# A decoder layer on eight cores: the projections of the own rows in column tiles of TensorE, in plain fp32

## The chip, the cores and the metric

The kernel runs on the 8 cores of one Trainium2 chip, with no exchange between them. The time is the device time of the slowest core, in microseconds (us). A stretch of "10 to 20" is counted from the first instruction of the profiled execution.

## The reference, cut to what matters

One decoder layer for 512 positions, width 1024, fp32. In outline:

```
h   = rms_norm(x, norm1_w)
u   = h @ w_in                      # q, k/v, gates, z, x/B/C, dt, ga, gb
a   = nsa_mixer(q, k..., v...)      # 16 heads x 64: compressed, selected, window
y   = ssd_mixer(z, xbc, dt)         # 32 heads x 64, then 2048 columns
m   = sigmoid(ga) * (a @ w_proj_a) + sigmoid(gb) * (y @ w_proj_b)
x1  = x + m @ w_out
h2  = rms_norm(x1, norm2_w)
v   = causal_depthwise_conv(h2 @ w_up)      # width 3, 5632 columns
out = x1 + (silu(v[:, :2816]) * v[:, 2816:]) @ w_down
```

Each core gives 64 positions of the output. The convolution of width 3 needs the 2 positions before them as well, so everything behind the mixers is computed for 66 rows, and the last product for 64.

## The kernel before, in words

Each core computes keys, values and the scan over the whole window of 512 positions (blocks KC, KS, KW, B, X), and all else for its last 66 rows only: Q, Z0, Z1, GA, GB (from `w_in`), PB0/PB1 and PA0/PA1 (`w_proj_b`, `w_proj_a`), OUT0/OUT1 (`w_out`), U0 to U5 (`w_up`) and DN (`w_down`). The weights are cut into 175 units of 512 KB (one, S, is smaller); for the 66-row blocks a unit is either one k-tile of 128 rows by 1024 columns or two k-tiles by 512 columns. SP loads the units in order into a ring `wraw` of 10 buffers, and into 4 more (`wraw_more`) from unit `MORE_FROM`, the third of OUT0. A buffer is loaded again when TensorE is through with what it held (`mm_done`).

For the 66 rows, the rows are the stationary operand and 512 columns of weights stream past. There are two ways of doing a unit:

- split (`products`, `three`): ScalarE rounds the weights to `w_high` (L1258), VectorE forms `w_low` (L1570), and TensorE adds three fp32r products, lines L889, L890, L891, for each 512 columns;
- plain (`plain`, L937): one fp32 matmul for each 512 columns, which shows as two records. Z0 and 3 units of Z1, 4 of GA, 4 of GB and 24 of U0 to U5 are done so. Both ways use up to 66 of 128 columns of the array.

DN (`down`, L957) is plain with 64 rows, and its two halves of 512 output columns go to partitions 0 to 63 and 64 to 127 of one PSUM bank, that is to the two 64-column tiles of the array.

The order of the work on every engine is written out by hand: `STEPS` is the list of unit steps, and `schedule` puts side jobs (attention: sc, tp, pv; scan: seg, st, yo, yd; transposes: yT, yaT, mT, x1T, uT) between the steps, moved by the tables `SHIFT` and the lags. In the last third, in order: the last X unit ends at 332.3; GA and GB with the end of attention and of the scan; PB0 and PB1 from 374.6; PA0, PA1, OUT0, OUT1, where a half of 512 columns is merged and transposed while the other half is still being multiplied; U0 to U5 from 431.5; DN from 503.7.

Of the kernel before, what the change touches and what calls it, by code (L numbers as in the profile page):

```python
# [19 lines left out]
F32 = mybir.dt.float32  # L20
F32R = mybir.dt.float32r
I32 = mybir.dt.int32
ALU = mybir.AluOpType
# [12 lines left out]
CN = M + 6  # L36
D = 1024
# [24 lines left out]
RAWS, MORE, HIGHS, LEAD = 10, 4, 5, 4  # L62
# [5 lines left out]
for _g in range(G):  # L68
    for _h in range(2):
# [4 lines left out]
               GB=("w_in", C_GB, KD), PA0=("w_proj_a", 0, KD), PA1=("w_proj_a", 512, KD), PB0=("w_proj_b", 0, 2 * KD), PB1=("w_proj_b", 512, 2 * KD),  # L74
               OUT0=("w_out", 0, KD), OUT1=("w_out", 512, KD), DN=("ffn_w_down", 0, FB))
UP = 5
for _b in range(UP + 1):
    OWN_SRC[f"U{_b}"] = ("ffn_w_up", 512 * _b, KD)
HALF = ("C", "PA0", "PA1", "PB0", "PB1", "OUT0", "OUT1", f"U{UP}")
BLOCKS = ("Z0", "KC0", "KC1", "S", "Q", "KS", "B0", "B1", "C", "X00", "X01", "X10", "Z1", "X11", "KW", "X20", "X21", "X30", "X31",  # L80
          "GA", "GB", "PB0", "PB1", "PA0", "PA1", "OUT0", "OUT1", "U0", "U1", "U2", "U3", "U4", "U5", "DN")
UNITS, BANKS, _pair = [], {}, 0
for _b in BLOCKS:
    if _b == "S":
        UNITS.append((_b, 0, KD, 80))
        continue
    if _b[:2] == "PB":
        if _b == "PB0":
            UNITS += [(f"PB{_h}", _k, 2, 512) for _ks in (range(0, 12, 2), range(12, 16, 2)) for _h in range(2) for _k in _ks]
        BANKS[_b] = (2 * _pair,)  # L90
        _pair = 1 - _pair
        continue
    if _b in WIN_COL:
        UNITS += [(_b, 4 * _q, 4, 256) for _q in range(2)]
    elif _b in KV_COL:
        UNITS += [(_b, 2 * _q, 2, 512) for _q in range(KD // 2)]
    elif _b in HALF:
        UNITS += [(_b, _k, 2, 512) for _k in range(0, OWN_SRC[_b][2], 2)]
    else:
        UNITS += [(_b, _k, 1, 1024) for _k in range(OWN_SRC[_b][2])]  # L100

    if _b in KV_COL:
        BANKS[_b] = (2 * _pair, 2 * _pair + 1, 2 - 2 * _pair, 3 - 2 * _pair)
    else:
        BANKS[_b] = (2 * _pair, 2 * _pair + 1)[:1 if _b in HALF else 2]
        _pair = 1 - _pair
# [3 lines left out]

CAND = [u for u, x in enumerate(UNITS) if x[0] in ("Z1", "GA", "GB") or x[0][0] in "UD" and not (x[0] == "DN" and x[1] == 0)]
EXTRA_PLAIN = (39, 40, 44, 61, 66, 67, 68, 70, 72, 73, 74, 109, 110, 114, 117, 119, 120, 123, 124, 127, 129, 131, 134,
               135, 137, 138, 140, 141, 142, 144, 147, 149, 150, 151, 152, 154, 155, 156, 157, 162, 165, 171)
EXTRA_PLAIN = tuple(sorted(set(EXTRA_PLAIN) | {u for u, x in enumerate(UNITS) if x[0] == "DN"}))
PLAIN = frozenset(u for u, x in enumerate(UNITS) if x[0] == "Z0") | frozenset(EXTRA_PLAIN)
# [4 lines left out]
MORE_FROM = FIRST["OUT0"] + 2  # L120
SLOT, BEFORE = [], []
_last = [None] * RAWS
for _u in range(len(UNITS)):
    if _u == MORE_FROM:
        _last += [None] * MORE
# [11 lines left out]
EARLY = FIRST["KC0"] + LEAD + 1  # L137
# [30 lines left out]
def end(block):  # L168
# [13 lines left out]
SHIFT = {  # L182
    ("CT",): -2,
    ("aT", 0): 4, ("aT", 1): 2, ("aT", 2): 1, ("aT", 3): 2, ("aT", 4): -1, ("aT", 5): -3,
    ("bias",): -4,
    ("cb", 0): -2,
    ("cmax",): -2,
    ("comp1", 0): 1,
    ("comp2",): -4,
    ("csc", 0): -1, ("csc", 1): -2,  # L190
    ("ctap", 1): -2, ("ctap", 2): -2,
    ("dt",): 3,
    ("dt_exp",): -1,
    ("dt_ln",): 2,
    ("early", 10): 2, ("early", 11): 3, ("early", 12): -1, ("early", 8): -1, ("early", 9): 3,
    ("evC",): 1,
    ("evG", "GB"): 3,
    ("evK", 0, 0): -2, ("evK", 0, 1): -1,
    ("evQ",): 2,
    ("evS",): 3,  # L200
    ("evU", 0): -1, ("evU", 1): 3, ("evU", 2): 4, ("evU", 3): -1, ("evU", 4): -1, ("evU", 5): -2,
    ("evX", "B", 0): 1, ("evX", "B", 2): 1, ("evX", "X0", 1): 1, ("evX", "X1", 1): 1, ("evX", "X1", 2): -2, ("evX",
    "X1", 3): -2, ("evX", "X2", 0): 2, ("evX", "X2", 1): 3, ("evX", "X2", 2): -1, ("evX", "X3", 0): 1, ("evX", "X3",
    2): 1,
    ("evZ", 0): 6, ("evZ", 1): 1,
    ("glu", 0): -2, ("glu", 1): -4, ("glu", 2): -2, ("glu", 3): 1, ("glu", 4): -3, ("glu", 5): -6,
    ("hT", 0): -1, ("hT", 1): 2,
    ("hidT",): -2,
    ("kT", 0, 1, 1): 3, ("kT", 1, 0, 0): -1, ("kT", 1, 0, 1): -2, ("kT", 1, 1, 1): -1,
    ("kcT",): 3,  # L210
    ("kn", 0, 0): 1, ("kn", 1, 1): -1,
    ("krs", 0, 0): -2, ("krs", 1, 0): 1,
    ("mT", 0): -1,
    ("masks",): -4,
    ("merge", "PA1"): -1, ("merge", "PB0"): -1, ("merge", "PB1"): 3,
    ("norm2",): -1,
    ("params",): -1,
# [5 lines left out]
    ("rstd", 0): -2,  # L223
# [18 lines left out]
    ("tap", "X2", 2, 2): 2, ("tap", "X2", 2, 3): 2, ("tap", "X2", 3, 1): 1, ("tap", "X2", 3, 2): 1, ("tap", "X2", 3,
    3): 2, ("tap", "X3", 0, 2): 3, ("tap", "X3", 0, 3): 2, ("tap", "X3", 1, 1): 1, ("tap", "X3", 1, 3): -1, ("tap",
# [10 lines left out]
    ("yTlo", 1): -1, ("yTlo", 3): -1,  # L254
    ("yaT", 0): -1, ("yaT", 1): 3,
    ("yd", 1): -2,
    ("yo", 0): 1,
    ("yz", 0): -1, ("yz", 1): 3, ("yz", 2): -1,
# [3 lines left out]
def schedule(lag):  # L262
# [108 lines left out]
    for g, n in enumerate((13, 15, 17, 26)):  # L371
        at(t + n, ("yT", g))
        at(t + n + 1, ("yTlo", g))
    at(t + 24, ("yn", 1))
    for n in range(2):
        at(end("PB1") - 5 + 2 * n, ("yaT", n))
    at(end("GA"), ("evG", "GA"))
    at(end("GB") + 1, ("evG", "GB"))
    for h in range(2):
        at(end(f"PB{h}"), ("merge", f"PB{h}"))  # L380
        at(end(f"PA{h}"), ("merge", f"PA{h}"))
        at(end(f"PA{h}") + 2 - h, ("mT", h))
        at(end(f"OUT{h}"), ("x1", h))
        at(end(f"OUT{h}") + 2, ("x1T", h))
    at(end("OUT1") + 4, ("norm2",))
# [1619 lines left out]
```

## Time and profile before

| | |
|---|---|
| median of 3 runs | 544.93 us (543.61 to 557.54) |
| profiled execution, its own time | 539.62 us |
| its span, slowest core | 537.8 us |
| spans of the eight cores | 531.1 to 537.8 us |
| TensorE busy, VectorE, ScalarE | 94%, 64%, 56% |
| weights and inputs read | 98.75 MB |

The profile is of core 3. Busy records of matmuls run about 0.17 us past the time at which the next one can stream, so the distance from one start to the next is read, or the chain of waits, where these overlaps are taken out.

### The profile page before, as it was taken

The numbers are of one execution on the slowest core, as the hardware profiler recorded it, in microseconds if no ns is written. First come the engines' busy times: TensorE is split into PE (matmuls) and PEld (weight loads), VectorE is DVE, ScalarE is ACT, GpSimd is POOL, SyncE is SP. The second block draws the span as 40 slices with busy tenths as digits, with TensorE's granted clock in tenths as the row PEclk, the third lists the DMA queues.
The fourth block names the chain that finished last, engine by engine and source line by source line (L and its number), as shares of the span: only waits on it lengthen the run. The fifth ranks groups of instructions, "written<-read, shape, count | busy, mean of one in ns | idle before, by whom it ended". The sixth has DMA issues, their size and how long they took to land.

```text
span 537.8 us, 7626 instructions; the slowest of 8 cores (531.1 to 537.8 us)
## 1 busy us (share of the span) xinstructions
PE 505.5 (94%) x2593; PEld 337.4 (63%) x2593; DVE 342.6 (64%) x723; ACT 301.0 (56%) x524; POOL 18.5 (3%) x43
## 2 busy tenths in 40 slices
PE   5869999999989999999999999999998899999964
PEld 2359769888867886678787887555655444444310
DVE  4536594367895567744776677688899665746310
ACT  3343871446585686845546595575676446756400
POOL 2000600000000000000000000000000000000000
PEclk9988999999999999999999999999999999999999
DMA  7979994043162125711332212666799999999995
GB/s 232 268 214 267 284 310 141 1 129 107 39 197 79 40 79 145 207 40 41 87 109 78 79 41 81 201 217 209 228 267 298 325 321 323 321 309 300 324 310 174
DMA packets 66196, 99.78 MB, mean 186 GB/s; under 512 B 9091, under 2 KB 27883, under 8 KB 66159
## 3 DMA queue, kind: packets, MB, share of 16 engines
q1 hardware_dynamic: 65999, 99.04, 60.5%
q8 instruction: 21, 0.34, 0.2%
q10 hardware_dynamic: 160, 0.26, 0.2%
q14 instruction: 16, 0.13, 0.1%
HBM read 98.75 MB, written 0.26 MB: 184 GB/s over the span
## 4 chain that ended last, share of the span: by engine, by line
PE 80%; DMA 10%; DVE 5%; ACT 2%; issue 2%; SPq 1%; ACTq 0%; DVEq 0%
PE g L889 16%; PE g L890 15%; PE g L891 15%; PE g L937 12%; PE a L885 5%; DMA xt<-in_x 3%; PE a L1163 3%; PE a L1069 3%; DVE w_low L1570 3%; DMA wraw<-in_ffn_w_down 2%; DMA wraw<-in_ffn_w_up 2%; PE a L1198 2%; DMA wraw_more<-in_ffn_w_down 2%; PE a L1144 1%; PE a L1145 1%
## 5 line engine op out<-in xcount | busy, mean ns | idle before, releaser
L1570 DVE TENSOR_TENSOR w_low<-wraw,w_high 128x1024 fp32r<-128x1024 f32 (+1 forms) x100 | 120.3, 1216 | 44.8 <-ACT w_high L1258 43.8
L1258 ACT ACTIVATE w_high<-wraw 128x1024 fp32r<-128x1024 f32 (+1 forms) x100 | 104.6, 1055 | 59.3 <-PE g L891 32.5
L889 PE MATMUL g<-hT_hi,w_high 128*128 128x512 f32 (+1 forms) x224 | 86.0, 384 | 5.1 <-ACT zs L1478 4.1
L890 PE MATMUL g<-hT_lo,w_high 128*128 128x512 f32 (+1 forms) x224 | 82.1, 367 | 0.0
L891 PE MATMUL g<-hT_hi,w_low 128*128 128x512 f32 (+1 forms) x224 | 81.9, 366 | 0.0
L889 PEld LDWEIGHTS g<-hT_hi,w_high 128*128 128x128 f32 x224 | 43.3, 194 | 13.2 <-DVE w_low L1570 5.7
L889 PE MATMUL g<-w_high,hT_hi 128*128 128x512 f32 (+2 forms) x114 | 47.7, 419 | 0.3 <-PE a L891 0.3
L891 PEld LDWEIGHTS g<-hT_hi,w_low 128*128 128x128 f32 x224 | 43.1, 192 | 7.2
L1813 DVE SCALAR_TENSOR_TENSOR xcx<-g,pcol,xcx 128x511 f32<-128x511 f32 (+2 forms) x60 | 43.9, 742 | 5.8 <-ACT xcx L1435 5.2
L890 PEld LDWEIGHTS g<-hT_lo,w_high 128*128 128x128 f32 x224 | 43.3, 193 | 6.3 <-issue 0.5
L890 PE MATMUL g<-w_low,hT_hi 128*128 128x512 f32 (+2 forms) x114 | 44.9, 394 | 0.0
L891 PE MATMUL g<-w_high,hT_lo 128*128 128x512 f32 (+2 forms) x114 | 44.9, 394 | 0.0
L937 PE MATMUL g<-wraw,htail 128*66 128x512 f32 x76 | 37.8, 634 | 2.5 <-DMA wraw<-in_w_in 2.5
L937 PE MATMUL g<-wraw,h2T 128*66 128x512 f32 x72 | 32.9, 592 | 1.9 <-DVE h2T_lo L1912 1.9
L1417 ACT ACTIVATE sneg<-sneg,negmx 66x512 f32<-66x512 f32 x32 | 23.0, 718 | 15.7 <-DVE negmx L1783 15.6
L1783 DVE CUSTOM_DVE_ANT_0 sneg<-a,hbias 66x512 f32<-66x512 f32 x32 | 21.8, 683 | 15.0 <-PE a L1145 12.3
L937 PEld LDWEIGHTS g<-wraw,htail 128*66 128x66 f32 x76 | 10.7, 148 | 21.0 <-issue 15.9
L889 PEld LDWEIGHTS g<-w_high,hT_hi 128*128 128x128 f32 (+2 forms) x114 | 19.0, 166 | 7.5 <-issue 1.5
L891 PEld LDWEIGHTS g<-w_high,hT_lo 128*128 128x128 f32 (+2 forms) x114 | 18.9, 165 | 7.6
L890 PEld LDWEIGHTS g<-w_low,hT_hi 128*128 128x128 f32 (+2 forms) x114 | 19.0, 166 | 6.5 <-issue 0.8
L1163 PEld LDWEIGHTS a<-vst,pT 128*66 128x66 f32 x256 | 19.9, 139 | 4.6 <-issue 1.7
L957 PE MATMUL g<-wraw,aT 128*64 128x512 f32 x64 | 16.4, 610 | 5.8 <-DMA wraw<-in_ffn_w_down 5.8
(298 smaller groups left out, 844.9 us busy)
## 6 DMA issues: line engine op xcount, KB each, us to landing
wraw<-in_w_in SPq DMA_DIRECT2D x152, 256.0 KB, 3.6
wraw<-in_ffn_w_up SPq DMA_DIRECT2D x64, 256.0 KB, 11.2
wraw<-in_w_proj_b SPq DMA_DIRECT2D x32, 256.0 KB, 3.8
wraw<-in_ffn_w_down SPq DMA_DIRECT2D x32, 256.0 KB, 10.3
wraw_more<-in_ffn_w_up SPq DMA_DIRECT2D x24, 256.0 KB, 11.3
wraw<-in_w_proj_a SPq DMA_DIRECT2D x16, 256.0 KB, 5.2
wraw_more<-in_ffn_w_down SPq DMA_DIRECT2D x12, 256.0 KB, 10.2
xt<-in_x SPq DMA_DIRECT2D x4, 512.0 KB, 9.0
```

The lines of the kernel that those rows point to most:

```text
L885: ins = nc.tensor.transpose(dst, src, ident[0:n, 0:n])
L889: nc.tensor.matmul(dst, lhs[0], rhs[0], start=first, stop=False)
L890: nc.tensor.matmul(dst, lhs[0], rhs[1], start=False, stop=False)
L891: return nc.tensor.matmul(dst, lhs[1], rhs[0], start=False, stop=last)
L937: ins = nc.tensor.matmul(bank[0:M, :], tail_of(name)(k)[0], w[:, kk, 512 * p:512 * (p + 1)], start=k == 0, stop=k == OWN_SRC[name][2] - 1)
L957: ins = nc.tensor.matmul(bank[OWN * h:OWN * (h + 1), :], lhs, w[:, 512 * h:512 * (h + 1)], start=k == 0 and n == 0, stop=k == FB - 1 and n ...
L1163: ins = nc.tensor.matmul(bank_p[0:M, 0:DH], pT[n % 2][:, M * j:M * (j + 1)], vst[:, j, h // R, :], start=j == 0, stop=j == NT - 1)
L1258: A.activation(high_of(u), raw_of(u), ACT.Copy).then_inc(w_hi, 1)
L1417: A.activation(s[:, :], s[:, :], ACT.Exp, scale=-1.0, bias=negmx[n % 2][:, :], accum_out=rsum[n % 4][:, :]).then_inc(p_exp, 1)
L1570: V.tensor_tensor(low_of(u), raw_of(u), high_of(u).bitcast(F32), ALU.subtract).then_inc(w_lo, 1)
L1783: V.tensor_tensor_reduce(sneg[n % 2][:, :], bank_s[0:M, :], hbias[n % 2][:, :], -1.0, 3e38, ALU.add, ALU.min, negmx[n % 2][:, :]).then_inc ...
L1813: ins = V.scalar_tensor_tensor(y, bank_of(blk, q % 2)[:, 0:T - back], col(0, c), y, ALU.mult, ALU.add)
```

## The change

All blocks of own rows but C (whose 72 rows feed the scan) and S now go through one function, `tiled`. The stationary operands are padded from 66 to 96 columns in a new order: the 64 own rows first, then the 2 neighbour rows with 30 columns of zeros or leftovers (`MZ`). For every k-tile of 1024 weight columns, TensorE does the own rows as 2 fp32 matmuls of 512 columns, one in each 64-column tile of the array, into one bank, and then the neighbour's rows as 4 fp32 matmuls of 256 columns, one in each 32-column tile, into a second bank. No unit of these blocks is split any more (Q, 5 units of Z1, 8 of GA and GB, all of PB, PA, OUT, and 20 of U0 to U5 were).

PB, PA and OUT are one block of 1024 columns each instead of two halves, so each k-tile is one unit; the bytes and the number of units stay. Results are evacuated as a 128x512 and a 128x256 tile; merges, transposes (now of 128x128) and the second norm follow that layout (`fold2`, `fold4` add up the sums of squares across partitions). The ring gets 8 more buffers instead of 4, where `w_high` and dead early tiles lay, from unit 71 on, when the last split unit (60) is through. Masks, positions and the order of query rows follow the new order of rows; the table `SHIFT` is another one.

```
+MZ = OWN + 32
...
-RAWS, MORE, HIGHS, LEAD = 10, 4, 5, 4
+RAWS, HIGHS, LATE, LEAD = 10, 5, 3, 4
...
-HALF = ("C", "PA0", "PA1", "PB0", "PB1", "OUT0", "OUT1", f"U{UP}")
+HALF = ("C", f"U{UP}")
 BLOCKS = ("Z0", "KC0", "KC1", "S", "Q", "KS", "B0", "B1", "C", "X00", "X01", "X10", "Z1", "X11", "KW", "X20", "X21", "X30", "X31",
-          "GA", "GB", "PB0", "PB1", "PA0", "PA1", "OUT0", "OUT1", "U0", "U1", "U2", "U3", "U4", "U5", "DN")
+          "GA", "GB", "PB", "PA", "OUT", "U0", "U1", "U2", "U3", "U4", "U5", "DN")
...
+def is_tail(name):
+
+    return name in OWN_SRC and name != "C"
+
+
+PLAIN = frozenset(u for u, x in enumerate(UNITS) if is_tail(x[0]))
 SPLIT_UNITS = [u for u in range(len(UNITS)) if u not in PLAIN]
 
 
 
-MORE_FROM = FIRST["OUT0"] + 2
+LAST_SPLIT = SPLIT_UNITS[-1]
+LATE_FROM = LAST_SPLIT + 1 + RAWS
...
+        yT = sb("yT", [P, 2 * KD, MZ])
...
+        def own_first(name):
+
+            return ([(bank_of(name, 0)[OWN * h:OWN * (h + 1), :], slice(0, OWN), slice(512 * h, 512 * (h + 1)), 0) for h in range(2)]
+                    + [(bank_of(name, 1)[32 * q:32 * q + HALO, 0:256], slice(OWN, M), slice(256 * q, 256 * (q + 1)), 1)
+                       for q in range(4)])
+
+        def half_of(name, n):
+
+            return bank_of(name, n)[:, 0:(512, 256)[n]]
...
-                if u == MORE_FROM:
-                    sp.wait_ge(pv_rel, len(ATTN))
+                if u == LATE_FROM:
+                    sp.wait_ge(mm_done, LAST_SPLIT + 1)
...
-            def plain(u):
+            def tiled(u):
 
                 name, k0, nk, cols = UNITS[u]
                 wait_loaded(pe, u)
-                if name != "Z0" and name[0] in "ZG":
-                    pe.wait_ge(ht_ready, 3)
-                w = raw_of(u).rearrange("p (k n) -> p k n", k=nk)
-                for p in range(len(BANKS[name])):
-                    if k0 == 0 and bank_use(name, BANKS[name][p]):
-                        pe.wait_ge(g_rel[BANKS[name][p]], bank_use(name, BANKS[name][p]))
-                    bank = bank_of(name, p)
-                    for kk in range(nk):
-                        k = k0 + kk
-                        if p == 0:
-                            ready(name, k)
-                        ins = nc.tensor.matmul(bank[0:M, :], tail_of(name)(k)[0], w[:, kk, 512 * p:512 * (p + 1)], start=k == 0,
-                                               stop=k == OWN_SRC[name][2] - 1)
-                ins.then_inc(mm_done, 1)
-
-            def down(u):
-
-                k = UNITS[u][1]
-                bank = bank_of("DN", 0)
-                if k == 0:
-                    pe.wait_ge(g_rel[BANKS["DN"][0]], bank_use("DN", BANKS["DN"][0]))
-                ready("DN", k)
-                whole, parts = tail_of("DN")(k)
-                if u in PLAIN:
-                    wait_loaded(pe, u)
-                    pairs_ = ((whole, raw_of(u)),)
-                else:
-                    wait_low(pe, u)
-                    pairs_ = ((parts[0], high_of(u)), (parts[1], high_of(u)), (parts[0], low_of(u)))
-                for n, (lhs, w) in enumerate(pairs_):
+                w, t = raw_of(u).rearrange("p (k n) -> p k n", k=nk), tail_of(name)
+                last = OWN_SRC[name][2] - 1
+                if k0 == 0:
+                    for b in BANKS[name][:1 if name == "DN" else 2]:
+                        if bank_use(name, b):
+                            pe.wait_ge(g_rel[b], bank_use(name, b))
+                for kk in range(nk):
+                    k = k0 + kk
+                    ready(name, k)
+                    n = cols // 2
                     for h in range(2):
-                        ins = nc.tensor.matmul(bank[OWN * h:OWN * (h + 1), :], lhs, w[:, 512 * h:512 * (h + 1)],
-                                               start=k == 0 and n == 0, stop=k == FB - 1 and n == len(pairs_) - 1)
+                        ins = nc.tensor.matmul(bank_of(name, 0)[OWN * h:OWN * (h + 1), 0:n], t[:, k, 0:OWN],
+                                               w[:, kk, n * h:n * (h + 1)], start=k == 0, stop=k == last)
+                    n = cols // 4
+                    for q in range(0 if name == "DN" else 4):
+                        ins = nc.tensor.matmul(bank_of(name, 1)[32 * q:32 * (q + 1), 0:n], t[:, k, OWN:MZ],
+                                               w[:, kk, n * q:n * (q + 1)], start=k == 0, stop=k == last)
                 ins.then_inc(mm_done, 1)
 
             def products(u, t):
                 name, k0, nk, cols = UNITS[u]
-                if name == "DN":
-                    down(u)
-                    return
                 if u in PLAIN:
-                    plain(u)
+                    tiled(u)
...
+            def whole(src, n):
+
+                return [(slice(P * j, P * (j + 1)), src[n][:, P * j:P * (j + 1)]) for j in range((4, 2)[n])]
...
+                if name == "PB" and k % 4 == 0:
+                    wait_job(pe, ("yT", k // 4))
+                if name in ("OUT", "U0") and k == 0:
+                    for n in range(2):
+                        wait_job(pe, ("mT" if name == "OUT" else "x1T", n))
...
+                    bank, n = start(ev), ev[1]
+                    pe.wait_ge(m_ready, n + 1)
+                    transposes([(bank[:, c], x) for c, x in whole(mrg, n)]).then_inc(t_fill, 1)
+                elif kind == "x1T":
+                    bank, n = start(ev), ev[1]
+                    wait_read(pe, "OUT", n)
+                    transposes([(bank[:, c], x) for c, x in whole(x1, n)]).then_inc(t_fill, 1)
...
+                    for src, rows, c, n in own_first(name):
+                        ins = A.activation(zs[ev[1]][rows, c], src, ACT.Silu, scale=1.0 if ev[1] else tail_rstd[rows, :])
+                        if n == 0 and c.start or c.stop == D:
+                            ins.then_inc(g_rel[BANKS[name][n]], 1)
...
+                        w = (512, 256)[n] if b < UP else (256, 128)[n]
+                        A.activation(utok[b % 2][n][:, 0:w], bank_of(name, n)[:, 0:w], ACT.Copy,
+                                     scale=rstd2[:, n:n + 1]).then_inc(g_rel[BANKS[name][n]], 1)
```

## Rows read from the trace of the kernel before

**Rows 1.** The page: busy time by engine, DMA in 40 slices, the splitting line of VectorE.
```profile
PE 505.5 (94%) x2593; PEld 337.4 (63%) x2593; DVE 342.6 (64%) x723; ACT 301.0 (56%) x524; POOL 18.5 (3%) x43
...
DMA  7979994043162125711332212666799999999995
GB/s 232 268 214 267 284 310 141 1 129 107 39 197 79 40 79 145 207 40 41 87 109 78 79 41 81 201 217 209 228 267 298 325 321 323 321 309 300 324 310 174
...
L1570 DVE TENSOR_TENSOR w_low<-wraw,w_high 128x1024 fp32r<-128x1024 f32 (+1 forms) x100 | 120.3, 1216 | 44.8 <-ACT w_high L1258 43.8
```

**Rows 2.** Busy time of the engines in four stretches (windows).
```profile
core 3: us, PE busy (x) PEld busy (x) DVE busy (x) ACT busy (x) POOL busy (x), PEclk, DMA share, GB/s
332.80:374.60 41.80, 41.76 (x225) 23.30 (x223) 32.62 (x74) 26.53 (x46) 0.00 (x0) 1.00 0.68 208
374.60:431.46 56.86, 51.19 (x268) 30.39 (x267) 47.90 (x73) 36.32 (x43) 0.00 (x0) 1.00 0.89 276
431.46:503.70 72.24, 72.13 (x260) 32.04 (x260) 42.03 (x78) 42.02 (x86) 0.00 (x0) 1.00 1.00 315
503.70:537.80 34.10, 22.74 (x93) 5.33 (x92) 6.38 (x19) 5.30 (x17) 0.00 (x0) 0.96 0.81 262
```

**Rows 3.** Chain of work, 355 to 359: start, us, what.
```profile
355.75 0.44 PE a L885 x4
...
356.66 1.72 PE g L937 x4
358.38 0.23 PE g L889
```

**Rows 4.** TensorE in order of time, 499 to 510.
```profile
499.68 0.41 PE L885 MATMUL a<-ident,utok 66*128 66x66 f32 x4
499.93 1.88 PE L937 MATMUL g<-wraw,h2T 128*66 128x512 f32 x4
...
501.89 1.88 PE L937 MATMUL g<-wraw,h2T 128*66 128x512 f32 x4
503.71 4.51 PE L957 MATMUL g<-wraw,aT 128*64 128x512 f32 x20
508.15 0.47 PE L885 MATMUL a<-ident,utok 66*128 66x66 f32 x4
508.55 1.08 PE L957 MATMUL g<-wraw,aT 128*64 128x512 f32 x4
509.45 3.01 PE L957 MATMUL g<-wraw_more,aT 128*64 128x512 f32 x12
```

**Rows 5.** TensorE in order of time, 101 to 103.
```profile
101.24 0.40 PE L891 MATMUL g<-w_high,hT_lo 128*128 128x512 f32 x1
101.56 1.97 PE L1086 MATMUL a<-cw,hid 128*31 128x64 f32 x32
```

**Rows 6.** TensorE in order of time, the unit begun at 514.83.
```profile
514.83 1.08 PE L957 MATMUL g<-wraw,aT 128*64 128x512 f32 x4 [0.71 <-DMA wraw<-in_ffn_w_down]
```

**Rows 7.** Chain of work at the end, 503 to 534.
```profile
503.78 4.47 PE g L957 x20
...
532.30 1.07 PE g L957 x3
```

**Rows 8.** Waits of TensorE, 374 to 504 (total us, times, longest).
```profile
PE g L937 <- DVE h2T_lo L1912: 1.9, 1, 1.9
PE a L885 <- DVE mrg L1928: 1.2, 2, 0.9
```

**Rows 9.** VectorE in order of time, 411 to 430.
```profile
411.13 0.69 DVE L1928 TENSOR_TENSOR mrg<-mrg 66x512 f32<-66x512 f32 x1
...
429.70 0.42 DVE L1909 TENSOR_TENSOR h2T<-a,pcol 128x264 f32<-128x264 f32 x1
```

**Rows 10.** Issues of weight transfers on the queue of SP.
```profile
351.06 36.58 SPq L774 DMA_DIRECT2D wraw<-in_w_proj_b  x32
...
412.03 12.11 SPq L774 DMA_DIRECT2D wraw<-in_ffn_w_up  x16
```

More of the change, by code:

```diff
@@ L104 @@
     else:
-        BANKS[_b] = (2 * _pair, 2 * _pair + 1)[:1 if _b in HALF else 2]
+        BANKS[_b] = (2 * _pair, 2 * _pair + 1)[:1 if _b == "C" else 2]
         _pair = 1 - _pair
 FIRST = {b: min(u for u, x in enumerate(UNITS) if x[0] == b) for b in BLOCKS}
[L111 to L115, printed above, removed]
+def is_tail(name):
+    return name in OWN_SRC and name != "C"
+PLAIN = frozenset(u for u, x in enumerate(UNITS) if is_tail(x[0]))
 SPLIT_UNITS = [u for u in range(len(UNITS)) if u not in PLAIN]
-MORE_FROM = FIRST["OUT0"] + 2
+LAST_SPLIT = SPLIT_UNITS[-1]
+LATE_FROM = LAST_SPLIT + 1 + RAWS
 SLOT, BEFORE = [], []
@@ L372, in schedule @@
         at(t + n, ("yT", g))
-        at(t + n + 1, ("yTlo", g))
     at(t + 24, ("yn", 1))
     for n in range(2):
-        at(end("PB1") - 5 + 2 * n, ("yaT", n))
+        at(end("PB") - 5 + 2 * n, ("yaT", n))
     at(end("GA"), ("evG", "GA"))
     at(end("GB") + 1, ("evG", "GB"))
[L379 to L385, printed above, removed]
+    at(end("X31") + 8, ("xt",))
+    for n in range(2):
+        at(end("PB"), ("merge", "PB", n))
+        at(end("PA"), ("merge", "PA", n))
+        at(end("PA"), ("mT", n))
+        at(end("OUT"), ("x1", n))
+    for n in range(2):
+        at(end("OUT"), ("x1T", n))
+    at(end("OUT") + 1, ("x1n",))
+    at(end("OUT") + 1, ("norm2",))
     for b in range(UP + 1):
         at(end(f"U{b}"), ("evU", b))
-        at(end(f"U{b}") + 3, ("uT", 2 * b))
-        at(end(f"U{b}") + 4, ("uT", 2 * b + 1))
-        at(end(f"U{b}") + 9, ("silu", b))
-        at(end(f"U{b}") + 12, ("glu", b))
-        at(end(f"U{b}") + 13, ("aT", b))
+        at(end(f"U{b}") + 2, ("uT", 2 * b))
+        at(end(f"U{b}") + 3, ("uT", 2 * b + 1))
+        at(end(f"U{b}") + 5, ("uconv", b))
+        at(end(f"U{b}") + 7, ("silu", b))
+        at(end(f"U{b}") + 8, ("glu", b))
     last = len(STEPS) - 1
@@ L554, in program @@
         middle = ExitStack()
-        xcx_ = [sb(f"xcx{i}", [P, 4, T], c=middle) for i in range(2)]
+        xcx_ = [sb(f"xcx{i}", [P, 4, T + HALO], c=middle) for i in range(2)]
         xd2 = sb("xd2", [P, 3, T], c=middle)
@@ L615, in program @@
         bank_s, bank_t, bank_p = bankA[0:3]
-        w_loaded = [sem(f"w_loaded{i}") for i in range(RAWS + MORE)]
+        w_loaded = [sem(f"w_loaded{i}") for i in range(RAWS + HIGHS + LATE)]
         w_hi, w_lo, mm_done = sem("w_hi"), sem("w_lo"), sem("mm_done")
@@ L847, in _, with less @@
+            seq.done(iota(cpos[:, :], [[16, NC]], 0, 0))
             iota(tpos[:, :], [[P, NT]], 0, 1).then_inc(mask_iota, 1)
-            iota(tailpos[:, :], [[1, 1]], T0, 1).then_inc(mask_iota, 1)
+            seq.done(iota(prow_no[:, :], [[1, 1]], 0, 1))
             seq.fence()
-            V.affine_select(out=negdist[:, :], in_=negdist[:, :], compare_op=ALU.is_ge, fill=NEG, base=T0,
-                            pattern=[[-1, T]], channel_multiplier=1).then_inc(mask_iota, 1)
-            V.affine_select(out=negdist_c[:, :], in_=negdist_c[:, :], compare_op=ALU.is_ge, fill=NEG, base=T0 - 31,
-                            pattern=[[-16, NC]], channel_multiplier=1).then_inc(mask_iota, 1)
+            def less(n, *steps):
+                for at_, step in steps:
+                    seq.done(V.tensor_scalar(pterm[:, 1:2], prow_no[:, :], float(at_), -float(step), ALU.is_ge, ALU.mult))
+                    seq.fence()
+                    seq.done(V.tensor_tensor(n, n, pterm[:, 1:2], ALU.add))
+                    seq.fence()
@@ new lines, in _ @@
+            seq.done(V.tensor_tensor(negdist_c[:, :], negdist_c[:, :], cvis[:, :], ALU.add))
+            seq.fence()
+            pool.sem_inc(mask_iota, 1)
+            for t, n in ((fold2, 2), (fold4, 4)):
+                w = P // n
+                seq.done(V.tensor_copy(foldw[:, 0:w], ident[:, 0:w]))
+                seq.fence()
+                for i in range(1, n):
+                    seq.done(V.tensor_tensor(foldw[:, 0:w], foldw[:, 0:w], ident[:, w * i:w * (i + 1)], ALU.add))
+                    seq.fence()
+                V.tensor_copy(t[:, :].rearrange("p (i w) -> p i w", i=n),
+                              foldw[:, 0:w].unsqueeze(1).broadcast_to((P, n, w))).then_inc(const_ready, 1)
+                pool.wait_ge(const_ready, 6 + n // 4)
@@ L1101, in _ @@
                                              start=c2 == c, stop=c2 == NT - 2)
-                    nc.tensor.matmul(bank[0:M, 3 * SH:4 * SH], tri_le[:, C0:P], adt[:, NT - 1, :], start=True,
+                    nc.tensor.matmul(bank[0:M, 3 * SH:4 * SH], tri_le[:, P - OWN:P + HALO], adt[:, NT - 1, :], start=True,
                                      stop=True).then_inc(t_fill, 1)
@@ L1181, in _ @@
                     pe.wait_ge(cc_ready, 1)
-                    nc.tensor.matmul(bank[:, 0:M], Bf[:, g, :], Cf[:, g, CN - M:CN], start=True, stop=True).then_inc(t_fill, 1)
+                    nc.tensor.matmul(bank[:, 0:M], Bf[:, g, :], Cf[:, g, CN - OWN:CN + HALO], start=True, stop=True).then_inc(t_fill, 1)
                 elif kind == "xT":
@@ L1189, in _ @@
                     else:
-                        ins = transposes([(bank[0:M, P * q:P * (q + 1)], xc(f"X{g}")[:, q, T0:T]) for q in range(4)])
+                        ins = transposes([(bank[0:M, P * q:P * (q + 1)], xc(f"X{g}")[:, q, T - OWN:T + HALO]) for q in range(4)])
                     ins.then_inc(t_fill, 1)
@@ L1211, in _ @@
                     pe.wait_ge(cc_ready, 1)
-                    nc.tensor.matmul(bank[0:M, :], Cf[:, g, CN - M:CN], state[:, :], start=True, stop=True).then_inc(t_fill, 1)
+                    nc.tensor.matmul(bank[0:M, :], Cf[:, g, CN - OWN:CN + HALO], state[:, :], start=True, stop=True).then_inc(t_fill, 1)
                 elif kind == "yd":
@@ L1526, in _ @@
                 elif kind == "uT":
+                    b, n = divmod(ev[1], 2)
+                    js = up_tiles(b)
+                    w = js.stop - js.start
                     wait_fill(act, ev)
-                    js = up_tiles(ev[1])
-                    for j in range(js.stop - js.start):
-                        c = js.start + j
-                        A.activation(uc[:, c, :], job_bank(ev)[:, M * j + HALO:M * (j + 1)], ACT.Identity, scale=col(2, FW2 + c),
-                                     bias=col(2, FBI + c))
@@ L1955, in _ @@
                     seq.fence()
-                    seq.done(V.tensor_tensor(a, a, b, ALU.add))
+                    seq.done(V.tensor_tensor(a, a, z, ALU.add))
                     seq.fence()
```

559 lines of the change are left out of this document (283 added, 276 removed), and 36 rows, old and new, of the table SHIFT.

## The prediction

> **What bounds the kernel now.** I read the page first [rows 1]: TensorE has work on record in 94% of the span, and only the last slices show it less than full, while the DMA share stands at 9 in the ten slices ahead of the last. The table of stretches puts this into places [rows 2]: up to 503.7 TensorE is full (72.13 of 72.24 us behind 431.5), with VectorE and ScalarE at two thirds; behind 503.7 it is busy for 22.74 of 34.10 us. So until 503.7 the price of TensorE's instructions decides, and in DN the transfers do: units there stand alone and wait for their weights, 0.71 us ahead of the one at 514.83 [rows 6], and the last ends at 533.4 [rows 7]. Last I read TensorE in order of time for the prices [rows 3 to 5], its waits [rows 8], VectorE's steps between stages [rows 9] and SP's queue [rows 10].
>
> **Prices of the two old ways.** A fp32r product of 512 columns takes 0.23 us of the chain, so a split unit (six) takes 1.39 us; a plain unit shows as four records and takes 1.72 us, 0.43 for each pass of 512 columns [rows 3]. Splitting costs VectorE 1.2 us a unit [rows 1], but beside TensorE.
>
> **Price of the new way.** DN shows what two column tiles do: 20 records, five units, take 4.47 us of the chain with the tail of the last [rows 7], 0.86 us a unit where the same columns untiled take 1.72. A unit standing alone takes 1.08 us [rows 6], two passes of 0.43 and the tail, so both tiles run in step. The own rows therefore cost 0.86 us. The quarters have half the columns; if four tiles run in step as two do, they cost two passes of 0.21, 0.43 us. Nothing in the trace has four tiles: the bound below is this 0.43, and above 0.86 (only two at a time). I take 0.43, since the nearest row shows no loss at all from the second tile.
>
> The third term is the change from one shape of tile to another. From the plain unit at 501.89, whose four passes stream until 503.61, to the first DN pass go 0.10 us, and that DN pass is 0.05 longer than the others. Around the transposes inside DN it can be counted as a whole [rows 4]: the ten passes begun at 503.71 stream until 508.05; then come four transposes, which take 0.25 where no tile changes (499.68 to 499.93), and a unit of 0.86; the next unit starts at 509.45. That is 1.40 us for 1.11 of work, 0.3 us for two changes, 0.15 each. Thirty-two small matmuls with 31 stationary columns [rows 5] say much the same: their weights too come only 0.09 us after the last product has streamed (101.24 + 0.23). Between split and plain units, which both use the whole array, there is nothing (356.66 + 1.72 = 358.38) [rows 3]. The new unit changes twice, from 64-column to 32-column tiles and back. The bounds of a change are 0 and 0.2 (the gap and all of a first pass's excess on both sides); I take 0.15, that of DN. Sum: 0.86 + 0.43 + 0.30 = 1.60 us a unit. That is 0.21 more than a split unit and 0.12 less than a plain one.
>
> The Trainium skill says that a change of tiling mode, not of tile, drains TensorE (TensorEngine Tiling (Array Packing), Tiling Modes, Key Properties). The gaps of 0.1 us around DN agree with it, and it speaks against this change, which asks for two changes in each unit; without it the unit would be 1.29 us. The skill also has a measured speedup of 2.38 for three column tiles of 32 (TensorE: Matmul & The Clock Gate, Part 3), four fifths of the full gain. As an estimate from that page the quarters would take 0.54 instead of 0.43 us, 12 us more over 108 units; DN's two tiles show no such loss.
>
> **The sum, by stages, against the profiled execution.**
> - Front. Z0 waits for its transfers and gains nothing. Q (8 split units) +1.7. Z1: 5 x 0.21 - 3 x 0.12 = +0.7. Where attention or scan work stands between two units there is a third change, since it uses the whole array: some 10 here, +1.5. The splits that go leave VectorE and ScalarE freer, but TensorE has only about 2 us of recorded idle in 50 to 350, so I give -2. The zeroing, the longer mask setup on GpSimd and six evacuations instead of two or four for Q and Z hide beside TensorE; uncovered they would cost 1 to 3 us.
> - GA, GB: 8 x 0.21 - 8 x 0.12 = +0.7, and 13 more changes (13 of the 15 places between units hold other work), +2.0.
> - PB, PA, OUT: 32 x 0.21 = +6.7; 10 more changes +1.5; transposes of 128 columns take 0.11 us instead of 0.06 [rows 3, 4], +0.7 with the small matmul of the norm.
> - Waits between stages: 1.9 and 1.2 us [rows 8], and with three smaller ones 5.5 us, before. VectorE's share of them goes with the splits. But PA and OUT are now whole blocks: merge, transposes, copy and then OUT lie in a line with nothing of the next block to cover them (two steps of VectorE at 0.69, one of about 0.4, transposes of 0.44 and their copy of about 0.42, with hand-overs about 3) [rows 3, 9], and so with x1 ahead of U0 (about 3). I enter 0.
> - U0 to U5: 20 x 0.21 - 24 x 0.12 = +1.3; 33 transposes at 0.11 for 44 at 0.06, +1.2; 12 more changes +1.8; the four units of U5 have two k-tiles each, so 8 more changes, +1.2. Total +5.5.
> - DN: 29.7 us from 503.7 to 533.4. It is the transfers that set this, and they start late: SP issues PB until 387.6 and U from 412.0 [rows 10], each held by a buffer that TensorE frees, at 208 and 276 GB/s [rows 2]; the queue is full only behind 400. With 18 buffers from unit 71 on, open when X31 ends at 332, SP runs 18 units ahead. 104 units of 0.524 MB are 54.5 MB, 173 us at the 315 GB/s of 431 to 504: the last could land at 505. TensorE would come to DN only at about 520, so DN runs at its own price, 22 x 0.86 and two interruptions = 20 us: -9.6.
>
> Together: 1.9 + 2.7 + 8.9 + 0 + 5.5 - 9.6 = +9.4 us. Span 537.8 to 547, the execution's own 539.62 to 549. The median of the runs shown lies 5.3 above that execution; I add the same 9 us to it: 554.
>
> **Rivals.**
> 1. No drain between 64- and 32-column tiles, and none around them worth naming. For it: no row has that pair. Against it: every change of tile shape in the trace has its gap. Then the unit is 1.29 us, 108 units save 33 us on the forecast and the 46 extra changes another 7: 547 - 40 = 507, about where the transfers end too (505 and the 4.4 us behind DN, 510). Median 517; faster.
> 2. The change costs half of what I take (the next weights are in sooner where only the tile's width changes): 16 us less, 538. No change.
> 3. The quarters run two at a time, or each waits for both passes of the one before. For it: four streams at once are shown nowhere. Against: DN's two tiles in step. +0.43 x 108 = 46 us: 600. It decides once a unit's quarters take over 0.45 us: every 0.1 there is 11 us. This is the mechanism on the slow side, where already 0.02 us more in a unit passes the bound of 2%.
> 4. The gap in DN stays, since the transfers are no faster when all eight cores ask earlier: DN would lose up to 9.6 us of gain, 564. Against: 325 GB/s is what they have now, and they get 70 us more of time.
> 5. The change doesn't do what it says: the four quarters could land in one tile. They go to partitions 0, 32, 64, 96 of a bank as DN's halves go to 0 and 64, so I give it nothing of its own; it would look like 3.
>
> **How the numbers follow.** Forecast 0.52, rival 1 0.18, rival 2 0.12, rival 3 0.13, rival 4 0.05. Within the forecast the range is 544 to 563 (a change at 0.13 to 0.18, waits of 3 us more or less). About 2% is what a measurement of this kernel can tell from no change: 534 to 556. Faster: rival 1, and a little of the edges, 0.22. Slower: rivals 3 and 4 and four tenths of the forecast, 0.40. Within: 0.38. The range must take in rival 1 and 2 and the edge of the forecast, and leaves out rival 3: 514 to 568.
>
> **What would show it.** In the profile after: the first own-row pass of one unit and that of the next 1.6 us apart in U0 to U5, made of 0.86, a gap of 0.1, 0.43 and a gap of 0.1; DMA share full from 332 on for a while and then held by TensorE at 0.524 MB per 1.6 us; DN's units 0.86 apart, with no DMA wait; two waits of about 3 us at OUT and U0; no `w_high` behind 332. I am wrong if units follow each other at 1.3 us (then the transfers bound the last 170 us), or at over 1.7.

## The result and the profile after

The changed kernel's median is 549.1 us of 4 runs (548.78 to 564.16); the kernel before, run again beside it, had a median of 550.75 us of 4 runs (543.61 to 557.54). In some executions, of before as of every kernel below, some cores are granted a lower clock and the time is longer, so ratios leave these out. The ratio is then 1.0087, with a 95% interval of 1.0054 to 1.012: the change costs 0.5 to 1.2%. In a later comparison, beside eleven runs of before (median 541.65), the unaltered changed kernel took 549.27 to 549.69 (547 to 550 had been expected), a ratio of 1.0145 (1.0121 to 1.017). So the change costs 5 to 8 us; the forecast of +9 us is 1.7%.

The profiled execution of the changed kernel took 548.8 us, its span is 547.0 (core 1), for 539.62 and 537.8 before. The page, for [rows 1]: TensorE's and VectorE's busy time, TensorE's granted clock, and the DMA rows in 40 slices.

```profile
PE 521.7 (95%) x3412; PEld 302.6 (55%) x3412; DVE 252.9 (46%) x619; ACT 232.4 (42%) x468; POOL 25.3 (5%) x68
...
PEclk9988999999999999999999999999999879999999
DMA  7999993043162116520422225997889778999991
GB/s 193 277 253 273 280 294 119 1 120 112 40 192 78 55 62 193 155 57 22 117 77 78 78 75 131 295 312 250 230 261 306 240 234 255 314 299 295 315 308 42
```

VectorE lost 90 us of work and ScalarE 69, and neither matters: TensorE has 16 us more. The transfers run at 295 and 312 GB/s from slice 26 on, where they had 201 and 217, and the last slice has 42. They are early now, and TensorE ends the kernel. The stretches cut at the same events, the starts of GA, PB, U0 and DN, for [rows 2]:

```profile
334.90:380.40 45.50, 45.44 (x344) 19.10 (x344) 22.14 (x67) 20.94 (x40) 0.00 (x0) 1.00 0.97 294
380.40:444.10 63.70, 59.31 (x453) 16.89 (x452) 12.95 (x40) 5.01 (x14) 0.00 (x0) 0.97 0.85 252
444.10:522.90 78.80, 78.80 (x612) 21.44 (x612) 17.18 (x37) 23.48 (x70) 0.00 (x0) 0.96 0.93 287
522.90:547.00 24.10, 19.99 (x95) 6.37 (x91) 3.04 (x8) 3.06 (x11) 0.00 (x0) 0.99 0.52 155
```

Up to GA the change costs 2.1 us (334.9 for 332.8), GA and GB 3.7 (45.5 for 41.8), PB to OUT 6.8 (63.7 for 56.9), U0 to U5 6.6 (78.8 for 72.2), and from DN's start to the end 10.0 come back (24.1 for 34.1). Together +9.2.

One of these cuts is not quite the same event: before, the first record of PB starts at 374.61, but the work ahead of it streams until 375.17. By the chains, GA and GB cost 3.2 us more and PB to OUT 7.3:

```profile
375.17 0.23 PE g L889
...
380.48 1.01 PE g L969 x4
```

These are the slowest cores of both profiles, 3 and 1, and each comparison of stages is one of two single cores. Before's core 3 was the last of its eight to reach GA (332.65; the others came there at 327.1 to 330.7), while the changed kernel's cores all came at 333.7 to 335.3. By the medians of the eight cores the front costs 5.0 us, not 2.1; and by the median span the change costs 10.6 us (545.2 for 534.6).

The units themselves, TensorE in order of time in U0, for [rows 4]:

```profile
457.21 1.08 PE L969 MATMUL g<-wraw,h2T 128*64 128x512 f32 x4
458.22 0.64 PE L973 MATMUL g<-wraw,h2T 128*32 128x256 f32 x8
458.79 1.08 PE L969 MATMUL g<-wraw,h2T 128*64 128x512 f32 x4
```

A unit is 1.58 us (457.21 to 458.79). Its own rows take 1.01 until the quarters start, 0.86 of streaming and 0.15 for the change; the quarters 0.57, 0.43 and 0.14. Eight quarter records in 0.57 us mean that all four tiles stream at once.

New are two stretches where TensorE's clock falls. The chain at the start of OUT:

```profile
422.96 0.61 PE g L973 x8
...
427.07 1.81 PE g L969 x4
428.88 1.01 PE g L973 x8
429.89 1.43 PE g L969 x4
431.31 0.57 PE g L973 x8
431.88 1.01 PE g L969 x4
```

Merge, transposes and copy leave TensorE without a unit for 3.5 us (423.57 to 427.07), with nothing but transposes between. Behind it the same matmuls take 1.81 and 1.01 us instead of 1.01 and 0.57, until 431. The same happens after the 2.7 us ahead of U0, 441.40 to 444.09:

```profile
444.09 1.76 PE g L969 x4
445.86 1.01 PE g L973 x8
446.87 0.94 PE a L1258 x4
447.81 1.91 PE g L969 x4
449.72 1.01 PE g L973 x8
450.73 1.25 PE g L969 x4
451.98 0.57 PE g L973 x8
```

The granted clock, in the stretches around both:

```profile
428.00:432.00 4.00, 4.00 (x25) 0.84 (x24) 0.00 (x0) 0.00 (x0) 0.00 (x0) 0.66 0.53 167
432.00:438.00 6.00, 6.00 (x48) 1.23 (x46) 0.00 (x0) 0.00 (x0) 0.00 (x0) 1.00 0.83 236
...
444.00:448.00 4.00, 3.91 (x18) 1.61 (x20) 0.15 (x1) 0.00 (x0) 0.00 (x0) 0.54 0.61 209
448.00:452.00 4.00, 4.00 (x20) 0.64 (x22) 1.96 (x13) 0.00 (x0) 0.00 (x0) 0.60 0.44 136
```

0.54 is TensorE nearly all the time at 1.2 of 2.4 GHz. The two units ahead of 431.88 take 4.81 us instead of 3.16, and three from 444.09 to 452.55, with the small matmul of the norm, 8.46 instead of 4.74 and about 0.5: 1.6 and 3.2, some 5 us. Before the change TensorE waited 1.93 us ahead of U0 and kept its clock:

```profile
431.46 3.62 PE L937 MATMUL g<-wraw,h2T 128*66 128x512 f32 x8 [1.93 <-DVE h2T_lo L1912]
...
431.46:435.46 4.00, 4.00 (x11) 1.47 (x12) 3.00 (x4) 1.77 (x5) 0.00 (x0) 1.00 0.98 319
```

Now the waits themselves, to be set beside [rows 8] (total us, times, longest):

```profile
PE a L926 <- DVE mrgA L1961: 1.7, 1, 1.7
PE g L969 <- DVE h2T L1977: 1.0, 1, 1.0
PE a L926 <- DVE x1A L1966: 0.9, 1, 0.9
PE g L969 <- ACT mT L1526: 0.6, 1, 0.6
PE a L926 <- DVE mrgH L1961: 0.2, 1, 0.2
```

TensorE is without work for 4.4 us in all, where it was for 5.5 before; ahead of U0 for 1.9, about as long as before. So the length of the idle time alone does not decide over the clock. Neither do the waits as a whole: in the same execution cores 2 and 5 went through both of them, as long and with the same transposes, and kept their clock (spans 542.5 and 542.7). Core 2 at U0:

```profile
442.77 1.08 PE L969 MATMUL g<-wraw_high,h2T 128*64 128x512 f32 x4 [0.99 <-DVE h2T L1977]
...
444.89 1.08 PE L969 MATMUL g<-wraw_high,h2T 128*64 128x512 f32 x4
```

The other six lost about 1.5 us behind the wait of OUT and 1.5 (core 1: 3.1) behind that of U0. In the later profile of the same kernel four of the eight cores lost clock, and the slowest of them, at 548.0, had lost as much as core 1 here. One such core is enough, since the slowest core is the time.

DN, for [rows 6, 7], runs without one wait for its weights, its last records being:

```profile
530.70 4.46 PE L969 MATMUL g<-wraw_high,aT 128*64 128x512 f32 x20
534.99 2.75 PE L969 MATMUL g<-wraw_late,aT 128*64 128x512 f32 x12
537.57 5.32 PE L969 MATMUL g<-wraw,aT 128*64 128x512 f32 x24
```

### The profile page after: what moved, and what is told of

Read it like the earlier page. It is cut to its first block, busy times and chain, and to the rows that moved or that the text cites. A ratio compares the mean times of both kernels' runs of the same rounds, so it can differ in the third digit from the quotient of the medians.

```text
span 547.0 us, 9041 instructions; the slowest of 8 cores (542.5 to 547.0 us)
## 1 busy us (share of the span) xinstructions
PE 521.7 (95%) x3412; PEld 302.6 (55%) x3412; DVE 252.9 (46%) x619; ACT 232.4 (42%) x468; POOL 25.3 (5%) x68
## 4 chain that ended last, share of the span: by engine, by line
PE 87%; SPq 5%; ACT 3%; issue 1%; DMA 1%; DVE 1%; DVEq 0%
PE g L969 24%; PE g L973 12%; PE g L930 11%; PE g L932 10%; PE g L931 10%; PE a L926 6%; PE a L1083 3%; PE a L1178 3%; SPq L787 2%; SPq L821 2%; DMA xt<-in_x 1%; PE a L1213 1%; PE a L1159 1%; PE a L1160 1%; ACT zs L1503 1%
## 5 line engine op out<-in xcount | busy, mean ns | idle before, releaser
L1611 DVE TENSOR_TENSOR w_low<-wraw,w_high 128x1024 fp32r<-128x1024 f32 (+1 forms) x37 | 44.8, 1210 | 31.8 <-ACT w_high L1278 31.3
L1278 ACT ACTIVATE w_high<-wraw 128x1024 fp32r<-128x1024 f32 (+1 forms) x37 | 38.5, 1049 | 35.9 <-PE g L932 21.9
L969 PE MATMUL g<-wraw,htail 128*64 128x512 f32 x136 | 38.5, 645 | 4.8 <-DMA wraw<-in_w_in 4.4
L930 PE MATMUL g<-w_high,hT_hi 128*128 128x512 f32 (+1 forms) x72 | 29.8, 414 | 0.0
L932 PE MATMUL g<-w_high,hT_lo 128*128 128x512 f32 (+1 forms) x72 | 28.2, 392 | 0.0
L931 PE MATMUL g<-w_low,hT_hi 128*128 128x512 f32 (+1 forms) x72 | 28.1, 391 | 0.0
L1447 ACT ACTIVATE pT<-a 128x264 f32<-128x264 f32 x32 | 12.2, 383 | 28.4 <-PE a L926 23.6
L969 PE MATMUL g<-wraw,h2T 128*64 128x512 f32 (+1 forms) x96 | 24.2, 582 | 0.0
L973 PE MATMUL g<-wraw,htail 128*32 128x256 f32 x272 | 22.3, 400 | 0.0
L1850 DVE SCALAR_TENSOR_TENSOR ya<-a,psc,ya 66x64 f32<-66x64 f32 x32 | 8.8, 276 | 27.4 <-PE a L1178 27.2
```

Of the source, the lines that this page charges most:

```text
L930: nc.tensor.matmul(dst, lhs[0], rhs[0], start=first, stop=False)
L931: nc.tensor.matmul(dst, lhs[0], rhs[1], start=False, stop=False)
L932: return nc.tensor.matmul(dst, lhs[1], rhs[0], start=False, stop=last)
L969: ins = nc.tensor.matmul(bank_of(name, 0)[OWN * h:OWN * (h + 1), 0:n], t[:, k, 0:OWN], w[:, kk, n * h:n * (h + 1)], start=k == 0, stop=k = ...
L973: ins = nc.tensor.matmul(bank_of(name, 1)[32 * q:32 * (q + 1), 0:n], t[:, k, OWN:MZ], w[:, kk, n * q:n * (q + 1)], start=k == 0, stop=k == ...
L1278: A.activation(high_of(u), raw_of(u), ACT.Copy).then_inc(w_hi, 1)
```

## Experiments

**1. No change of shape inside a unit.** The own rows go to the array in four 32-column tiles; the results land where they did.

```
                     for h in range(2):
-                        ins = nc.tensor.matmul(bank_of(name, 0)[OWN * h:OWN * (h + 1), 0:n], t[:, k, 0:OWN],
-                                               w[:, kk, n * h:n * (h + 1)], start=k == 0, stop=k == last)
+                        for r in ((0, 64),) if name == "DN" else ((0, 32), (32, 64)):
+                            ins = nc.tensor.matmul(bank_of(name, 0)[OWN * h + r[0]:OWN * h + r[1], 0:n], t[:, k, r[0]:r[1]],
+                                                   w[:, kk, n * h:n * (h + 1)], start=k == 0, stop=k == last)
```

> The own rows go through the 32-column tiles too: rows 0 to 31 and 32 to 63 of each half are two matmuls of 512 columns, so that nothing between the first and the last matmul of a unit changes the shape of the tile, and nothing between two neighbouring units. Same results at the same places, eight fp32 matmuls a unit instead of six. Theory (each change of shape costs 0.15 us): a unit takes 0.86 + 0.43 = 1.29 us instead of 1.58; some 105 changes inside units and 70 between units go, 25 us, span 547 to about 522. Rival (the 0.29 us is the price of starting four tiles, or of many short matmuls): the unit stays at 1.58 or gets longer, span 547 to 560. Second rival (only two tiles stream at once where both halves are read twice): own rows 1.72, unit about 2.2, span over 600.

The profiled execution took 528.15 us, span 526.4. Its chain in U:

```profile
453.63 0.86 PE g L970 x8
454.49 0.43 PE g L974 x8
454.92 0.86 PE g L970 x8
455.78 0.43 PE g L974 x8
```

A unit is 1.29 us, though it has 16 records for 12 before: the whole 0.29 us belongs to the two changes of shape, and four tiles of 512 columns stream at once as well as four of 256. DN starts at 494.68, 28 us earlier than in the changed kernel, and then it waits for weights from its 14th unit on:

```profile
507.31 1.08 PE L970 MATMUL g<-wraw_late,aT 128*64 128x512 f32 x4 [0.32 <-DMA wraw_late<-in_ffn_w_down]
508.65 1.08 PE L970 MATMUL g<-wraw_late,aT 128*64 128x512 f32 x4 [0.26 <-DMA wraw_late<-in_ffn_w_down]
510.35 1.08 PE L970 MATMUL g<-wraw_late,aT 128*64 128x512 f32 x4 [0.62 <-DMA wraw_late<-in_ffn_w_down]
```

So TensorE reaches DN 28 us earlier, DN takes 7.6 us longer on account of the transfers, and 20.6 are left of the span. Of the 28, 3.2 are the clock that the changed kernel's core 1 lost at U0 and that no core lost there in this execution; the other 25 are what the changes of shape were expected to give. The theory holds and both rivals fall. The kernel's three other executions took 542.15, 544.2 and 544.85 us.

> The kernel of same_shape once more, for its time: its profiled execution took 528 us and the three timed ones 542 to 545. Theory: the units at 1.29 us are what the kernel does, undisturbed executions take 526 to 531. Rival: the denser use of the array costs clock in most executions, and 542 is its usual time.

528.8 us in the profiled execution (all cores at 521.7 to 525.8), 542.05 to 544.33 in five others and 595.76 in one. The 528.15 and 528.8 us are 2.4% less than before's 541.65; with one such execution in each of the two comparisons there is no interval for it. But the rival's 542 is what nine of the eleven executions took or exceeded; in the eight of 542 to 545 us, two or four cores had a granted clock of 0.93 to 0.94 and spans of 537.7 to 542.6, and the rest 520.4 to 527.3. That the denser use of the array brings this clock, as the rival has it, is not shown.

**2. Half the changes between units.** Odd k-tiles do the neighbour's rows first.

```
+                    for part in (own,) if name == "DN" else (neighbours, own) if k % 2 else (own, neighbours):
+                        ins = part()
```

> Odd k-tiles do the neighbour's rows first and the own rows second, so that two units that stand side by side meet in the same shape. The matmuls are the same, only their order. Theory (0.15 us a change): one change less for each of some 70 places between neighbouring units, 10 us, span about 537; in a pair of units one sees 3.16 us become 2.87. Rival (a price of starting four tiles after two, or of the first pass of each group): the pair keeps 3.16 less at most one start, or all of it, span 545 to 547.

Span 535.6, 11.4 us less, of which 1.6 are clock that its slowest core did not lose behind the wait of OUT; the ratio to before is 0.9928 (0.9895 to 0.9962), by the three executions of 537.31 to 537.95 (the other four took 551.75 or more). TensorE in order of time:

```profile
449.87 1.08 PE L971 MATMUL g<-wraw_late,h2T 128*64 128x512 f32 x4
450.78 1.03 PE L971 MATMUL g<-wraw,h2T 128*64 128x512 f32 x4
451.74 1.07 PE L978 MATMUL g<-wraw,h2T 128*32 128x256 f32 x16
452.74 1.94 PE L971 MATMUL g<-wraw,h2T 128*64 128x512 f32 x8
```

From 449.87 to 452.74 stand two units, 2.87 us for 3.16. The matmuls are the same ones, but a pair of units now has two changes of shape instead of four. With experiment 1 this fixes the price of a change at 0.145 us from two sides.

**3. TensorE kept busy in the two waits.**

```
+            def busy(bank, *ks):
+
+                for nk_ in ks:
+                    nc.tensor.matmul(bank[:, 0:96 * nk_], ident[:, :], yT[:, 0:nk_, :], start=True, stop=True)
...
+                if k0 == 0 and name in ("OUT", "U0"):
+                    busy(bank_of(name, 1), *((4,) if name == "OUT" else (4, 3)))
...
                 elif kind == "mT":
                     bank, n = start(ev), ev[1]
+                    if n == 0:
+                        busy(bank, 4, 4, 3)
...
                 elif kind == "x1T":
                     bank, n = start(ev), ev[1]
+                    if n == 0:
+                        busy(bank, 4, 3)
```

> Full-width fp32 matmuls of no use are put into TensorE's two long waits, ahead of OUT and ahead of U0 (five and four of 0.4 to 0.65 us, into banks that the next matmul overwrites). Theory: the granted clock stays at its upper level behind both waits, where it now falls to 1.2 GHz for some 3 and 7 us; this gives back 1.6 + 3.5 = 5 us less what the fillers run over the waits, span 542 to 543. Rival: the clock falls whatever TensorE does there (few columns in use), or the fillers delay the transposes: span 546 to 549.

The clock stays up, on all eight cores. The stretches of this kernel in which the changed one shows 0.66, 0.54 and 0.60:

```profile
428.00:432.00 4.00, 3.90 (x28) 1.18 (x28) 0.00 (x0) 0.93 (x2) 0.00 (x0) 1.00 0.70 258
...
444.00:448.00 4.00, 4.00 (x28) 1.43 (x29) 1.42 (x7) 0.00 (x0) 0.00 (x0) 1.00 0.63 222
448.00:452.00 4.00, 4.00 (x36) 1.02 (x36) 1.30 (x9) 0.00 (x0) 0.00 (x0) 1.00 0.78 253
```

U0's first unit comes at 444.83 and the second at 446.95, 2.12 us on with the norm's matmul between, for 3.72. The span is 544.6, 2.4 less, between what the two sides said. The stages say why it isn't more. From PB's start to U0's every core of this kernel takes 62.4 us and from U0 to DN 75.65; the changed kernel's core 1 takes 63.7 and 78.8, and its cores 2 and 5, which kept their clock, 62.1 and 75.65. So the fillers cost 0.3 us on every core, and on one like core 1 they bring 4.4 on balance; 2.0 of these are hidden here because this profile's slowest core came to GA at 336.83, for 334.81. In its eight executions the kernel took 544.67 to 546.35, where the changed kernel took 549.27 to 549.69, which fits the 4.4. The ratio to before is 1.0067 (1.0047 to 1.0087). The mechanism is the theory's, as far as it goes: with the fillers none of the 16 cores of two profiles (this one and experiment 5's) lost its clock there, without them 10 of the 16 of the changed kernel's two. Why a core among the 16 loses it and its neighbour doesn't stays open.

**4. The late buffers left out.** The line that adds the 8 buffers adds none; the ring stays at 10 buffers, four fewer than before the change.

```
     if _u == LATE_FROM:
-        _last += [None] * (HIGHS + LATE)
+        _last += [None] * 0
```

> The 8 late buffers are never used, the ring stays at 10. Theory: at 1.58 us a unit TensorE takes 332 GB/s, about what the transfers give, so the last ones are still nearly in time: at the start of DN ten of its 22 units are there and the other twelve need 20 us, as long as DN itself; span 549 to 552. Rival (the late buffers are what makes DN run without waits): DN waits again as before the change, up to 10 us, and units of U wait as well, span 557 or more.

Span 553.6, ratio 1.0263 (1.0215 to 1.0312). DN starts at 522.26, as early as with 18 buffers, and then has its gaps again:

```profile
PE g L969 <- DMA wraw<-in_ffn_w_down: 5.1, 10, 1.3
```

That is the line of its waits (total, times, longest); in order of time the last units are:

```profile
547.14 1.08 PE L969 MATMUL g<-wraw,aT 128*64 128x512 f32 x4 [0.25 <-DMA wraw<-in_ffn_w_down]
548.47 1.08 PE L969 MATMUL g<-wraw,aT 128*64 128x512 f32 x4 [0.26 <-DMA wraw<-in_ffn_w_down]
```

It lasts 27.3 us (to 549.55) for 20.0. My estimate of 2 to 5 us for this was too low, and the rival's 10 too high: 6.6. TensorE's slower pace does not put the transfers ahead by itself. Of the 9.7 us that DN gained, 7.3 go without the buffers. What the 14 buffers of before would give in the changed kernel was not run.

**5. Both edits, 1 and 3.**

> Both edits together: own rows in 32-column tiles, and full-width fillers in the two waits ahead of OUT and U0. Theory: in same_shape DN waits for its weights again from its 13th unit on, so what the fillers give back (2.4 us of the changed kernel's span) is lost to the transfers: span 524 to 527, no better than same_shape. Rival (TensorE still bounds it): 522 to 524.

Span 526.5, own time 528.24 in the profiled execution, 543.22 to 544.38 in the four others. No better than experiment 1, as the theory had it: DN starts 1.1 us earlier (493.58 for 494.68) and waits for its weights that much longer. The difference at stake is small, since experiment 1 lost clock only behind the wait of OUT, and on five of eight cores.

**6. The own rows alone.** The quarters are done for the first k-tile of each block only.

```
-                    for q in range(0 if name == "DN" else 4):
+                    for q in range(4 if k == 0 and name != "DN" else 0):
...
-                                               w[:, kk, n * q:n * (q + 1)], start=k == 0, stop=k == last)
+                                               w[:, kk, n * q:n * (q + 1)], start=k == 0, stop=True)
```

> The neighbour's two rows are multiplied for the first k-tile of each block only (their results are then incomplete); evacuations, merges and transfers stay. A unit is 0.86 us and there is no change of shape in it. Theory: the span is that of the transfers, since 0.524 MB in 0.86 us is twice what they give; the last weights land at 505 to 520 and the span is 510 to 525, all of it below same_shape by at most 15 us. Rival (the waits between stages and the end of attention hold the queue back): span above 525.

532.91 us, from one execution. Four cores of it had a mean granted clock of 0.88 to 0.90 and spans of 528.9 to 531.2; the other four, at 0.975 to 0.983, took 511.3 to 516.0. Read on those, the theory holds: on core 2 the transfers take all of the stretch from 335 to 420.

```profile
335.00:420.00 85.00, 79.73 (x474) 31.49 (x472) 32.24 (x110) 22.63 (x52) 0.00 (x0) 1.00 1.00 307
```

TensorE then waits for weights in U0 to U5 and in DN, for some 23 us together. As an estimate from this one execution, 511 to 516 us is therefore what the weights ask of this order of work, however fast TensorE does the 66 rows.

## Why the prediction came out as it did

The result lies in the range, on the side forecast (slower by less than 2%). The prices of the new unit and of DN were right; several other terms were not, and one effect was missing altogether. Step by step, on the slowest cores:

- **The unit.** 1.60 forecast, 1.58 measured, in the same three parts. That four tiles run in step, for which there was no row, was right. That 64 to 32 columns costs what 128 to 64 does was right too; experiments 1 and 2 show the cost as such, 0.29 a unit and 0.29 a pair. Here the Trainium skill's drain at a change of tiling mode (TensorEngine Tiling (Array Packing), Tiling Modes) and the trace agree. The loss of a fifth that the Trainium skill's speedup of 2.38 for three column tiles (TensorE: Matmul & The Clock Gate, Part 3) would put on the quarters is not seen here, and the measurement decides: four tiles of 256 columns in two passes take 0.43 us, the full gain.
- **Front.** +1.9 forecast, +2.1 measured up to GA's first unit; that X31 itself ends 0.9 later (333.25) shows that part of this is work moved ahead of GA. The agreement is luck: before's slowest core was the last to come to GA, and by the medians of eight cores the front costs 5.0. The nearest that the traces show is the granted clock of the first 50 us, 0.86 to 0.97 on the eight cores for 0.93 to 1.00 before; that it accounts for the other 3 us is not shown.
- **GA and GB.** +2.7 forecast, +3.7 measured, +3.2 by the chains. I had counted the third change beside other work for 13 places; it is paid at 15 (14 of the 15 places between units, and behind the last unit), 0.3 us more.
- **PB to OUT.** +8.9 forecast, +6.8 measured, +7.3 by the chains, of which 1.6 are lost clock. The 32 units come to +6.1 for +6.7. The waits give back 1.1 where 0 was entered. Other work with its changes costs 0.7 more than before, where I had entered 2.2 (ten changes, of which eight are there, and longer transposes).
- **Waits between stages.** Entered at 0 and said to be about 3 us each; they are 3.5 and 2.7 with their transposes. Idle in them are 4.4 us, for 5.5 before, so this term should have been -1.1: the 5.5 held no transposes, my 3 and 3 did. And a consequence was missed: behind such a wait, with only transposes in it, the clock fell on most cores, and on the slowest that costs 5 us. This is the step that failed. In my text a wait cost its length.
- **U0 to U5.** +5.5 forecast, +6.6 measured, of which 3.2 are the clock: without it +3.4. Overcounted were the units (44 x 0.02) and the changes (9 places with other work for 12). The transposes were also added up wrongly: 33 at 0.11 for 44 at 0.06 is +1.0, not +1.2.
- **DN.** 20 us forecast, 20.0 measured, -9.6 against -9.7. The cause named was the ring of 18 buffers, and 7.3 of it go when the ring is left at 10 (experiment 4).
- **From the execution to the median.** The span came out at 547.0 as forecast, since overcounts and the clock cancel: this agreement is luck in part. The forecast time of 554 is 4.9 too high, because I added to both kernels the 5.3 us by which before's profiled execution lay below its median. The changed kernel's profiled execution (548.8) is its median (549.1), and before's runs had their median at 541.65 in the later comparison. That term should have been 0 for the new kernel. Measured against before, the change cost 5 to 8 us where 9 were forecast.

Of the rivals, the one without drains is out by experiments 1 and 2, half of a drain too; quarters two at a time, or all in one tile, are out by the records themselves (eight in 0.57 us); and DN's gap comes back only when the buffers go.

## What to carry to other kernels

Column tiles halve the price of narrow matmuls only as long as the shape stays: count the changes of shape, other work on TensorE included, at the 0.15 us each that they cost here, and cut the wider operand into the narrower tile if both are needed. When a block is made whole, look at what covered the hand-over from one stage to the next: such a wait can cost its length and the clock behind it, and full-width matmuls of no use in the wait kept the clock here. Look at the clock of every core, and not only of the slowest: two cores went through the same waits unharmed. And ask which bound comes next: here 28 us saved on TensorE were worth 21, because the weights then came last.

## What the hardware showed beyond that

- Splitting 64 stationary columns into two tiles of 32, with the same moving columns streamed for both, costs nothing: 8 records in 0.86 us, where 4 took 0.86.
- TensorE waited 1.93 us for U0 before the change and kept its clock. Behind waits of 3.5 and 2.7 us holding only six transposes each it fell to 1.2 GHz, for some 4 and 7 us on core 1, though the longest single idle times in them were 1.7 and 1.0 us. Cores 2 and 5 of the same execution kept theirs. Full-width matmuls in the same waits kept it up on all 16 cores profiled.
- One kernel, one execution: the eight cores of before came to GA at 327.1 to 332.7, and their GA and GB then took 41.95 to 41.98 us on every one. With TensorE full a stage repeats to hundredths; the cores part ahead of it and, by up to 2 us, in the waits of PB to OUT.
